# Attention scores of two heads issued in alternation into the two row halves of TensorE

**Profile.** The page is one execution under the profiler, slowest core; times in us unless marked ns, Lnnn a source line. Parts: engine busy times, 40 slices in busy tenths (PEclk is TensorE's granted clock), DMA queues, the critical chain, the costliest instruction groups (busy, mean ns, idle before and its releaser), DMA issues. The chain is left out here.

```text
span 4951.5 us, 44233 instructions
## 1 busy us (share of the span) xinstructions
PE 4247.2 (86%) x13470; PEld 2075.0 (42%) x13470; DVE 2835.5 (57%) x6696; ACT 1873.2 (38%) x5308; POOL 1596.3 (32%) x1414
## 2 busy tenths in 40 slices
PE   5999899978888888888888886999868888888887
PEld 3665366433433334333343332446533333333332
DVE  2331298236666666666666664206456666666665
ACT  1110265014444444444444443105234444444443
POOL 0000175004444444444444442000034444444443
PEclk8999899989999999999999998999989999999999
DMA  4542000449999999999999997200199999999998
GB/s 192 192 175 100 24 1 1 161 167 420 420 420 419 418 419 414 415 409 419 417 411 419 416 414 319 79 28 2 68 378 419 420 420 418 415 413 418 414 415 349
DMA packets 218686, 1515.00 MB, mean 306 GB/s; under 512 B 25464, under 2 KB 26424, under 8 KB 47824
## 3 DMA queue, kind: packets, MB, share of 16 engines
q0 software_dynamic: 184320, 1342.26, 65.7%
q1 hardware_dynamic: 34128, 169.91, 8.9%
HBM read 1495.20 MB, written 16.88 MB: 305 GB/s over the span
## 5 line engine op out<-in xcount | busy, mean ns | idle before, releaser
L1069 PE MATMUL ps<-pe_ring,pe_diag 128*128 128x512 f32 x5120 | 2489.2, 623 | 489.2 <-ACT pe_diag L1137 481.3
L1024 POOL DMA_INDIRECT pe_ring<-in_peer_uv,pe_ids x1280 | 1388.7, 1085 | 2677.2 <-PE ps L1069 1744.1
L1279 DVE CUSTOM_DVE_ANT_0 pe_ring<-pe_ring,pe_h 128x1024 f32<-128x1024 f32 x1280 | 1568.5, 1225 | 1077.8 <-DMA pe_ring<-in_peer_uv,pe_ids 1077.7
L1069 PEld LDWEIGHTS ps<-pe_ring,pe_diag 128*128 128x128 f32 x5120 | 926.1, 194 | 1898.0 <-ACT pe_diag L1137 1077.0
L1129 ACT ACTIVATE pe_act<-pe_dot 128x1 f32<-128x1 f32 x1280 | 259.5, 203 | 1708.1 <-DVE pe_dot L1279 1706.2
L1137 ACT ACTIVATE pe_diag<-ident,pe_weight 128x128 f32<-128x128 f32 x1280 | 513.8, 401 | 41.9
L1133 ACT ACTIVATE pe_weight<-pe_act,pe_gates 128x1 f32<-128x1 f32 x1280 | 377.3, 295 | 46.6 <-ACT pe_act L1129 0.4
L1039 PE MATMUL ps<-pe_wq,pe_hT 128*128 128x256 f32 x1280 | 293.2, 383 | 1.6 <-ACT pe_hT L1154 1.6
L1039 PEld LDWEIGHTS ps<-pe_wq,pe_hT 128*128 128x128 f32 x1280 | 245.3, 192 | 67.8 <-issue 37.7
L371 PE MATMUL ps<-y 128*128 128x512 f32 (+1 forms) x768 | 256.1, 492 | 6.9 <-DMA y<-in_w_xbc 6.9
L371 PEld LDWEIGHTS ps<-y 128*128 128x128 f32 x768 | 145.6, 192 | 113.2 <-issue 97.0
(11 more groups left out here) (211 smaller groups left out, 3754.3 us busy)
## 6 DMA issues: line engine op xcount, KB each, us to landing
ip_wz<-in_ada_w SPq DMA_DIRECT2D x20, 2048.0 KB, 8.1
pe_ring<-in_peer_uv,pe_ids POOLq DMA_INDIRECT x1280, 15.4
pe_wq<-in_peer_q_w SPq DMA_DIRECT2D x16, 1024.0 KB, 18.8
y<-in_w_xbc SPq DMA_DIRECT2D x24, 512.0 KB, 5.0
ada_w<-in_ada_w SPq DMA_DIRECT2D x4, 2048.0 KB, 13.6
ip_wz<-in_w_z SPq DMA_DIRECT2D x4, 2048.0 KB, 7.8
so_w<-in_ssd_out_w SPq DMA_DIRECT2D x4, 2048.0 KB, 18.5
ap_w<-in_w_qk SPq DMA_DIRECT2D x16, 512.0 KB, 3.4
```

The source lines that it names most:

```text
L1024: pool.indirect_dma_start(out=ring[:, n % SLOTS, :], out_offset=None, in_=ins[f"peer_uv{layer}"], in_offset=bass.IndirectOffsetOnAxis(ap=i ...
L1069: mm = nc.tensor.matmul(k.ps[:, 3 + 2 * (t % 2) + b, :], diag[:, n % NDIAG, :], ring[:, n % SLOTS, D + b * BANK:D + (b + 1) * BANK], start ...
L1279: V.tensor_tensor_reduce(out=ring[:, n % SLOTS, 0:D], in0=ring[:, n % SLOTS, 0:D], in1=h[:, t % 2, :], scale=1.0, scalar=0.0, op0=ALU.mult ...
```

**Starting point.**

| what | value |
|---|---|
| median of 3 runs | 4961.5 us (4953.31 to 4964.98) |
| the profiled execution | 4953.23 us, its span 4951.5 us |
| TensorE busy | 4247.2 us, 86% |
| VectorE busy | 2835.5 us, 57% |
| ScalarE busy | 1873.2 us, 38% |
| granted TensorE clock, mean | 0.961 of full speed |
| first score matmul of the attention stage | 3344.67 us |
| last output copy of the attention stage | starts at 3517.99 us |

**Reference program.**

```python
def diff_attend(q, k, v, lam):
    s = jnp.einsum('mbhqd,mbhkd->mbhqk', q, k).astype(jnp.float32)
    p = jax.nn.softmax(s, axis=-1)
    w = p[0] - lam * p[1]
    return jnp.einsum('bhqk,bhkv->bhqv', w.astype(v.dtype), v)
```

**Modification.** The scores are issued by pairs of heads. For one map of a pair, the four matmuls alternate between the even head's rows (0 to 63) and the odd head's rows (64 to 127); the even head's scores go to PSUM banks 0 and 1, the odd head's to banks 2 and 3, and one semaphore step covers both. The exponentials, maxima and sums have buffers for four heads. ScalarE and VectorE handle one map of both heads, and then the tail of one head of the pair before.

```diff
-        p = sb("at_p", [P, 2, 2, T])
+        p = sb("at_p", [P, 4, 2, T])
...
-            def score(n):
-                t, h = n // AH, n % AH
-                rows = slice(64 * (h % 2), 64 * (h % 2) + 64)
-                for mp in range(2):
-                    if n >= 1:
-                        pe.wait_ge(exped, 2 * (n - 1) + mp + 1)
-                    m = mp * 4 + h // 2
-                    for o_, a, c in ((0, 0, TL), (BANK, TL, CTX * P)):
-                        mm = nc.tensor.matmul(k.flat[:, mp * 2 * BANK + o_:mp * 2 * BANK + o_ + c], qT[rows, m, t * P:(t + 1) * P],
+            def score(j, mp):
+
+                t, pair = j // (AH // 2), j % (AH // 2)
+                if 2 * j + mp:
+                    pe.wait_ge(exped, 4 * j + 2 * mp)
+                m = mp * 4 + pair
+                for o_, a, c in ((0, 0, TL), (BANK, TL, CTX * P)):
+                    for odd in range(2):
+                        rows = slice(64 * odd, 64 * odd + 64)
+                        mm = nc.tensor.matmul(k.flat[:, odd * 2 * BANK + o_:odd * 2 * BANK + o_ + c], qT[rows, m, t * P:(t + 1) * P],
                                               kT[rows, m, a:a + c], start=True, stop=True)
-                    mm.then_inc(scored, 1)
+                mm.then_inc(scored, 1)
...
-            for n in range(N + 2):
-                if n < N:
-                    score(n)
-
-                if n >= 2:
-                    values(n - 2)
-                if 1 <= n <= N:
-                    turn(n - 1)
+            for j in range(N // 2 + 1):
+                for mp in range(2):
+                    if j < N // 2:
+                        score(j, mp)
+                    if j:
+                        turn(2 * (j - 1) + mp)
+                        if 2 * (j - 1) + mp:
+                            values(2 * (j - 1) + mp - 1)
+            values(N - 1)
...
+            for j in range(N // 2 + 1):
+                for mp in range(2):
+                    if j < N // 2:
+                        exp_scores(j, mp, 0)
+                        exp_scores(j, mp, 1)
+                    if j:
+                        n = 2 * (j - 1) + mp
+                        tail(n)
+                        if n:
+                            read_out(n - 1)
+            read_out(N - 1)
...
             def combine(n):
-                s = n % 2
-                dve.wait_ge(exped, 2 * n + 2)
+                s = n % 4
+                dve.wait_ge(exped, 4 * (n // 2) + 2 + n % 2 + 1)
...
-            for n in range(N + 1):
-                if n:
-                    combine(n - 1)
-                if n < N:
-                    for mp in range(2):
-                        dve.wait_ge(scored, 2 * n + mp + 1)
-                        V.tensor_reduce(nmax[:, n % 2, mp:mp + 1], k.flat[:, mp * 2 * BANK:mp * 2 * BANK + T], AX.X, ALU.max,
-                                        negate=True).then_inc(maxed, 1)
+            def find_max(j, mp, odd):
+
+                n = 2 * j + odd
+                dve.wait_ge(scored, 2 * j + mp + 1)
+                V.tensor_reduce(nmax[:, n % 4, mp:mp + 1], k.flat[:, odd * 2 * BANK:odd * 2 * BANK + T], AX.X, ALU.max,
+                                negate=True).then_inc(maxed, 1)
+
+            for j in range(N // 2 + 1):
+                for mp in range(2):
+                    if j < N // 2:
+                        find_max(j, mp, 0)
+                        find_max(j, mp, 1)
+                    if j:
+                        combine(2 * (j - 1) + mp)
```

More of the change, by code:

```diff
@@ L1478, in attend_stage @@
         nl = sb("at_nl", [P, 1])
-        p = sb("at_p", [P, 2, 2, T])
+        p = sb("at_p", [P, 4, 2, T])
         wT = sb("at_wT", [P, 2, T])
-        nmax, tot, inv = sb("at_nmax", [P, 2, 2]), sb("at_tot", [P, 2, 2]), sb("at_inv", [P, 2, 2])
+        nmax, tot, inv = sb("at_nmax", [P, 4, 2]), sb("at_tot", [P, 4, 2]), sb("at_inv", [P, 4, 2])
         lam_in, lam_sum, lam_exp = k.sem("at_lam_in"), k.sem("at_lam_sum"), k.sem("at_lam_exp")
@@ L1511, in turn @@
                 for t in range(NT):
-                    mm = nc.tensor.transpose(k.flat[:, 4 * BANK + t * P:4 * BANK + (t + 1) * P], p[:, n % 2, 0, t * P:(t + 1) * P], k.ident[:])
+                    mm = nc.tensor.transpose(k.flat[:, 4 * BANK + t * P:4 * BANK + (t + 1) * P], p[:, n % 4, 0, t * P:(t + 1) * P], k.ident[:])
                 mm.then_inc(turned, 1)
@@ L1547, in read_out, with exp_scores @@
                 nc.scalar.activation(o[:, n // AH, (n % AH) * AV:(n % AH + 1) * AV], k.ps[:, 6 + n % 2, 0:P], ACT.Copy).then_inc(read, 1)
-            for n in range(N + 2):
-                if n < N:
-                    if n >= 2:
-                        act.wait_ge(turned, n - 1)
-                    for mp in range(2):
[L1555 to L1561, removed]
+            def exp_scores(j, mp, odd):
+                n = 2 * j + odd
+                if n >= 4:
+                    act.wait_ge(turned, n - 3)
+                act.wait_ge(maxed, 4 * j + 2 * mp + odd + 1)
+                nc.scalar.activation(p[:, n % 4, mp, :], k.flat[:, odd * 2 * BANK:odd * 2 * BANK + T], ACT.Exp,
+                                     bias=nmax[:, n % 4, mp:mp + 1], accum_out=tot[:, n % 4, mp:mp + 1]).then_inc(exped, 1)
+            for j in range(N // 2 + 1):
[9 more added lines that the diff above has]
+            read_out(N - 1)
         @block.vector
```

**After the run.** Slower: a run takes 3.0% more time than it did.

| | median | lowest to highest | ratio to before, 95% interval |
|---|---|---|---|
| before | 4957.47 us (4 runs) | 4953.31 to 4964.98 | |
| after | 5109.82 us (4 runs) | 5104.57 to 5111.85 | 1.0302 (1.0291 to 1.0314) |

The kernel became 152 us slower. The profiled execution took 5108.33 us, its span is 5106.6 us, 155.1 us longer than before. In the trace after, the first score matmul of the attention stage starts at 3349.29 us and the last output copy at 3672.95 us, 323.7 us later; before they were 3344.67 and 3517.99 us, 173.3 us apart. The stage is 150.3 us longer, so nearly the whole loss is in it.

A forecast was written before the change was run, and what follows sets the result against it. The attention stage was taken as bound by one chain through VectorE and TensorE: thirty steps of 7.9 us add 88 us, about 5045 us; with the clock partly low, +145 us. Predicted 5110 us, range 5035 to 5185.

The forecast's parts named there:

- the part of the chain at full clock: Attention stage: thirty steps of 7.9 us in place of 4.97 add 88 us, about 5045 us in all.
- the part of the clock: TensorE in the attention stage: part of the steps at the low clock, near 10 us a step, +145 us.
- this chain: Attention step: scores 1.4, maxima 1.96, combine 2.0, transposes 0.75, values 1.45, handovers about 0.3, one after another: 7.9 us.
- The step at full clock: One attention step with TensorE's clock at 1.00: 7.9 us in place of 4.97.
- handovers: Waits between engines in one attention step, put at about 0.3 us of the 7.9 us.
- two bounds: Attention step: 7.9 us at full clock, 5045 us in all; about 11.5 us at clock 0.50, 5157 us.
- The overlap of the halves: Score matmuls of an even and an odd head run side by side: 2.8 us shrink to about 1.4.
- The way to the other side: Attention stage limited only by VectorE's 3.96 us: 32 steps save 32 us, about 4930 us; chance of faster 0.03.

**Why the prediction was right.**

The forecast was 5110 us (5035 to 5185), slower; measured were 5109.82 us. The mechanism held, but that the total is met to a microsecond is luck: the part of the chain at full clock was put some 10 us too high (5045 us, measured 5035.1) and the part of the clock some 10 us too low (65 us more, measured 74.7), and the two cancel. A step below is one score map of both heads of a pair with the tail of one older head; it answers to one head of the kernel before, which took 4.97 us.

**The main cause.** The loss comes from the place of the combine in VectorE's order. In the changed kernel VectorE takes the two maxima of the new scores first and then combines an older head, and TensorE's transpose, values and next scores stand behind that combine. With only the combine moved ahead of the maxima the changed kernel took 4951.1 us in place of 5109.8 us, 0.9979 of the kernel before (0.997 to 0.9989). With the maxima put ahead of the combine in the old kernel and nothing else changed, that kernel took 5021.2 us in place of 4960.7 us. The forecast named this chain, and both runs show it. About half of the loss is the chain itself, and the other half is the lower clock that TensorE has after the chain's gap of 3.9 us in every step.

**How the loss is made up.** The forecast said: chain at full clock 7.9 us a step and 5045 us, and something between that and 5157 us, since the clock would be down in part of the steps. With eight matmuls added in each gap, whose result nobody reads, the clock was at 1.00 in the steady part, a step took 7.56 us and the kernel 5035.1 us. So the chain costs about 75 us (5035.1 - 4960.7) and the lower clock another 75 us (5109.8 - 5035.1). By steps: 30 x (7.56 - 4.97) = 78 us and 30 x (10.24 - 7.56) = 80 us, near the same. The stage in the traces says it too, from its first score matmul to its last output copy: 173.3 us before, 247.9 us with the added matmuls, 323.7 us in the changed kernel.

**Terms that were off.** The step at full clock was sized 0.34 us too long, 7.9 us where 7.56 us were measured: from the start of the maxima to the transposes 3.81 us passed, where 3.96 us of VectorE's work and most of 0.3 us of handovers had been set down. The two maxima take 1.82 us together when nothing holds up the second, not 1.96 us. The scores were sized at 1.4 us and took 1.6 us to the start of the maxima. The clock's part was sized as "near 10 us a step, +145 us", a guess between two bounds; 10.24 us was measured. The guess pictured some steps at the low level and some at the full one. The trace shows something else: every step has both, with the full level mostly in the idle gap.

**The overlap of the halves.** The forecast let the scores shrink from 2.8 us to 1.4 us; at full clock they took 1.56 us, where 2.84 us were needed for as many columns before, a factor of 1.8. The page TensorEngine Tiling (Array Packing) of the Trainium skill, section Overview, gives a speedup of up to 2x for a dimension of at most 64; the trace agrees, with 1.8. The alternation that the change brings isn't what does it. With the even head's matmuls issued together and the odd head's behind them, the scores still took 2.33 us, against 2.35 us at the same mixed clock, and the kernel 5108.1 us.

**The way to the other side.** The forecast priced a kernel without the chain at 4930 us, with VectorE's 3.96 us as the only limit. With the combine put ahead, the step came down to 4.59 us and the kernel to 4951.1 us, not further: scores, maxima and exponential form a loop, since both maps of a pair use the same four banks. TensorE waits 0.88 us a step for the second exponential. That loop was missing in the price.

**What stays open.** The cost of the clock is measured, but not what makes it fall: in the old kernel with the maxima first it fell to 0.50 for some 7 us twice in the steady part, though TensorE's gaps there were 1.45 us, as in the heads in which it stayed at 1.00. Whether the kernel with the combine ahead would gain more with banks of their own for each map wasn't tried: two halves with two banks each fill banks 0 to 3, and transposes and outputs hold the other four.

**What to carry to other kernels.**

When a change reorders one engine's instructions, write down for each engine what it has to finish before the next one can start, and go once around the circle: a piece of work that had slack becomes critical if it is put behind a fresh wait. Old work, whose inputs are ready, belongs ahead of the work that waits for this step's results. And price a new gap of TensorE twice, once as the gap and once as the slower matmuls around it; here both were 75 us.

**What the runs showed of the hardware.**

- The granted clock followed the work with a delay: in a cycle of some 6.4 us of matmuls and 3.9 us of idleness it rose near the end of the matmuls, was at 1.00 for the first 2.7 us of idle time, and was at 0.50 when the next matmuls began. With TensorE busy 80.68 of 100 us and gaps of 0.88 us (the combine put ahead) it stayed at 1.00; with gaps of 1.45 us in steps of 6.63 us (the old kernel with the maxima first) it was 1.00 from 3400 to 3440 us, but 0.50 for some 7 us from about 3449 us and again from about 3525 us, where a step took 8.67 and 8.91 us. So with gaps of 1.45 us in every step the clock didn't stay up throughout. A clock that follows recent activity is also what the page TensorE: Matmul & The Clock Gate of the Trainium skill describes in Part 1: The HAM clock gate; these traces agree with 0.50 after the idle gap of 3.9 us.
- Matmuls of 64 rows on the two halves overlapped even in the kernel in which the program has the even head's 512 and 256 columns ahead of the odd head's (scores in 2.33 us, 2.35 us with alternation). In its records all four of 512 columns come ahead of the four of 256 columns, two at a time, as in the alternating kernel. So the odd head's 512 columns overtook the even head's 256 somewhere between program and array. The page TensorE: Matmul & The Clock Gate of the Trainium skill says that only weight loads are pulled ahead and that matmuls stay in program order (Part 2: What happens when you issue a matmul, the step on loading the weights); these records look different. Whether the order was changed before the program reached the chip or in it, these runs don't show.
